# Attention: rounded and low probabilities side by side, one output product of 512 columns for each key block

### What does this kernel compute?

```python
def block(args):
    qn, qr = args
    sc = (jnp.einsum('bqhd,bkhd->bhqk', qn, k_nope) + jnp.einsum('bqhd,bkd->bhqk', qr, k_rope)) * scale
    p = jax.nn.softmax(sc, axis=-1)
    return jnp.einsum('bhqk,bkhd->bqhd', p.astype(v.dtype), v)
```

### What does the change do?

The two tiles `pT_hi` and `pT_lo` become one, with both parts of a key block beside each other. One product of 512 columns then yields the rounded part's sums in columns 0 to 255 and the low part's in columns 256 to 511, so a unit's output fills a PSUM bank. DVE adds `o_low` to the lower 64 rows of the first 256 columns, and in a second addition the lower 64 rows of the other 256; the second waits on a semaphore of the first. The upper rows of the last 256 columns (low times low) are no longer part of the sum.

```diff
+        def part_of(unit, part):
+            return pT[unit % 2][:, :, part, :]
...
-        pT_hi = [m.sb(f"pT_hi{s}", [P, 8, 2 * P], F32R) for s in range(2)]
-        pT_lo = [m.sb(f"pT_lo{s}", [P, 8, 2 * P], F32R) for s in range(2)]
+        pT = [m.sb(f"pT_hi_lo{s}", [P, 8, 2, 2 * P], F32R) for s in range(2)]
...
-        ps_unit = [(... else ps_o)[:, 0:2 * P] for u in range(UNITS)]
+        ps_unit = [(... else ps_o)[:, 0:4 * P] for u in range(UNITS)]
...
-                act.activation(o_low[:, unit % 2, :], ps_unit[unit][V_DIM:P, :], ACT.Copy).then_inc(o_low_copied, 1)
+                act.activation(o_low[:, unit % 2, :], ps_unit[unit][V_DIM:P, 0:2 * P], ACT.Copy).then_inc(o_low_copied, 1)
...
-                nc.vector.tensor_tensor(o_out[:, b % 2, o_cols(unit)], ps_unit[unit][0:V_DIM, :], o_low[:, unit % 2, :], ALU.add).then_inc(o_added, 1)
+                to = o_out[:, b % 2, o_cols(unit)]
+                nc.vector.tensor_tensor(to, ps_unit[unit][0:V_DIM, 0:2 * P], o_low[:, unit % 2, :], ALU.add).then_inc(o_summed, 1)
+                dve.wait_ge(o_summed, UNITS * i + unit + 1)
+                nc.vector.tensor_tensor(to, ps_unit[unit][0:V_DIM, 2 * P:4 * P], to, ALU.add).then_inc(o_added, 1)
...
-                    nc.tensor.matmul(ps_unit[unit], both, pT_hi[unit % 2][:, k, :], start=k == 0, stop=False)
-                    last = nc.tensor.matmul(ps_unit[unit], both, pT_lo[unit % 2][:, k, :], start=False, stop=k == nk - 1)
+                    last = nc.tensor.matmul(ps_unit[unit], both, pT[unit % 2][:, k, :, :].rearrange("p a t -> p (a t)"), start=k == 0, stop=k == nk - 1)
```

More of the change, by code:

```diff
@@ L734, in phase_attention @@
         QUERY_FREE_AFTER = {2: 2, 4: 6, 5: 8}
-        ps_unit = [(ps_q if u in IN_QUERY_BANK else ps_s[1][:, BLK:2 * BLK] if u == UNITS - 1 else ps_o)[:, 0:2 * P] for u in range(UNITS)]
+        ps_unit = [(ps_q if u in IN_QUERY_BANK else ps_s[1][:, BLK:2 * BLK] if u == UNITS - 1 else ps_o)[:, 0:4 * P] for u in range(UNITS)]
         u_loaded, count_loaded, d_stored = m.sem("b_u_loaded"), m.sem("b_count_loaded"), m.sem("b_d_stored")
@@ L750, in phase_attention @@
             m.sem("b_" + x) for x in ("o_done", "inv_done", "o_low_copied", "o_added"))
-        sums_turned = m.sem("b_sums_turned")
+        sums_turned, o_summed = m.sem("b_sums_turned"), m.sem("b_o_summed")
         o_stored = [m.sem(f"b_o_stored{s}") for s in range(2)]
@@ L908, in round_probsT @@
                     act.wait_ge(t_done, HALVES * i + 2 * n + h + 1)
-                    act.activation(pT_hi[unit % 2][half_place(n, h)], ps_t[h][:, :].rearrange("p (k t) -> p k t", t=P),
+                    act.activation(part_of(unit, 0)[half_place(n, h)], ps_t[h][:, :].rearrange("p (k t) -> p k t", t=P),
                                    ACT.Copy).then_inc(t_hi_done, 1)
@@ L1017, in rest_probsT @@
                     at = half_place(n, h)
-                    nc.vector.tensor_tensor(pT_lo[unit % 2][at], ps_t[h][:, :].rearrange("p (k t) -> p k t", t=P),
-                                            f32(pT_hi[unit % 2][at]), ALU.subtract).then_inc(t_lo_done, 1)
+                    nc.vector.tensor_tensor(part_of(unit, 1)[at], ps_t[h][:, :].rearrange("p (k t) -> p k t", t=P),
+                                            f32(part_of(unit, 0)[at]), ALU.subtract).then_inc(t_lo_done, 1)
             def invert_sums(i):
```

### What does the profiler show before the change?

The page is one execution under the profiler, slowest core; times in us unless marked ns, Lnnn a source line. Parts: engine busy times, 40 slices in busy tenths (PEclk is TensorE's granted clock), DMA queues, the critical chain, the costliest instruction groups (busy, mean ns, idle before and its releaser), DMA issues. The chain is left out here.

```text
span 1280.1 us, 21801 instructions
## 1 busy us (share of the span) xinstructions
PE 1172.6 (92%) x7334; PEld 1053.8 (82%) x7334; DVE 914.8 (71%) x1438; ACT 708.4 (55%) x1330; POOL 393.2 (31%) x525
## 2 busy tenths in 40 slices
PE   5999998899999999989999926999999999999980
PEld 4999997788888888877888815999999999999970
DVE  7755544678878788776566784777777777777777
ACT  4222222676777677662222333677766676676765
POOL 2322210166652000002112252333344334333356
PEclk9999999999999999989999967999999999999995
DMA  8244475833222013038555546888888888888758
GB/s 308 83 161 161 144 266 199 273 105 116 79 84 59 13 32 120 14 97 236 177 174 162 187 158 214 264 267 273 261 283 271 279 273 285 277 267 263 246 145 323
DMA packets 161597, 243.15 MB, mean 190 GB/s; under 512 B 13280, under 2 KB 123456, under 8 KB 161536
## 3 DMA queue, kind: packets, MB, share of 16 engines
q1 hardware_dynamic: 151456, 206.97, 48.6%
q0 software_dynamic: 10080, 35.40, 10.0%
HBM read 180.16 MB, written 62.18 MB: 189 GB/s over the span
## 5 line engine op out<-in xcount | busy, mean ns | idle before, releaser
L2428 PE MATMUL ps_gate_up<-xT_hi_lo,w_hi 128*128 128x384 f32 x889 | 259.2, 356 | 0.0
L2429 PE MATMUL ps_gate_up<-xT_hi_lo,w_lo 128*128 128x192 f32 x889 | 223.0, 251 | 0.0
L2429 PEld LDWEIGHTS ps_gate_up<-xT_hi_lo,w_lo 128*128 128x128 f32 x889 | 169.8, 191 | 0.6
L2428 PEld LDWEIGHTS ps_gate_up<-xT_hi_lo,w_hi 128*128 128x128 f32 x889 | 167.4, 188 | 0.7
L2310 DVE TENSOR_TENSOR w_lo<-w_raw,w_hi 128x2048 fp32r<-128x2048 f32 x63 | 143.8, 2283 | 0.0
L1010 DVE TENSOR_REDUCE neg_max<-ps_scores 128x1 f32<-128x1024 f32 (+1 forms) x80 | 97.8, 1222 | 47.6 <-PE ps_scores L76 47.5
L2105 POOL TENSOR_TENSOR d_wait_carrier<-d_zero 128x1 f32<-128x1 f32 x79 | 43.2, 547 | 262.6 <-PE ps_xT L2418 143.6
L909 ACT ACTIVATE pT_hi<-ps_probsT 128x512 fp32r<-128x512 f32 x160 | 88.1, 597 | 56.5 <-PE ps_probsT L1150 54.6
L2233 ACT ACTIVATE w_hi<-w_raw 128x2048 fp32r<-128x2048 f32 x62 | 118.3, 1909 | 0.0
L921 ACT ACTIVATE probs<-ps_scores,neg_max 128x512 f32<-128x512 f32 x160 | 109.0, 695 | 14.1 <-DVE neg_max L1010 11.4
L1018 DVE TENSOR_TENSOR pT_lo<-ps_probsT,pT_hi 128x512 fp32r<-128x512 f32 x160 | 102.2, 678 | 3.7 <-ACT pT_hi L909 3.6
(11 more groups left out here) (335 smaller groups left out, 3262.8 us busy)
## 6 DMA issues: line engine op xcount, KB each, us to landing
w_raw<-in_w_down SPq DMA_DIRECT2D x32, 1024.0 KB, 6.2
hen_windows_then_w_o_raw<-in_w_gate SPq DMA_DIRECT2D x16, 1024.0 KB, 5.0
hen_windows_then_w_o_raw<-in_w_up SPq DMA_DIRECT2D x16, 1024.0 KB, 5.2
w_raw<-in_w_gate SPq DMA_DIRECT2D x16, 1024.0 KB, 11.1
w_raw<-in_w_up SPq DMA_DIRECT2D x16, 1024.0 KB, 10.2
scratch_x<-x SPq DMA_DIRECT2D x24, 512.0 KB, 2.7
scratch_v<-v_out SPq DMA_DIRECT2D x12, 512.0 KB, 5.7
v_hi_lo<-scratch_v SPq DMA_DIRECT2D x8, 768.0 KB, 5.0
```

What stands on the lines that cost most here:

```text
L2428: nc.tensor.matmul(ps[:, 0:2 * N], w_hi[chunk][:, at], xT[:, k, :], start=k == 0, stop=False)
L2429: nc.tensor.matmul(ps[:, 0:N], w_lo[chunk][:, at], xT[:, k, 0:N], start=False, stop=False)
```

### What were the times without the change?

| what | value |
|---|---|
| median of 3 runs | 1282.96 us (1280.76 to 1284.75) |
| the profiled execution | 1281.94 us, span 1280.1 us |
| PE busy | 1172.6 us, 92% of the span |
| PE weight loads busy | 1053.8 us, 82% |
| DVE busy | 914.8 us, 71% |
| ACT busy | 708.4 us, 55% |
| first and last transpose of the attention | 228.4 and 560.2 us from the span's start |

### What happened to the run time?

The edit hardly moved the run time (+0.2%).

The changed kernel takes 1285.3 us (median of 22 runs, 1282.07 to 1287.34) against 1282.96 us before (22 runs, 1279.18 to 1285.64). The ratio is 1.002, with a 95% interval of 1.0014 to 1.0027: slower by 2.3 us, a small loss that is clear of the noise.

What follows compares the result with a forecast made beforehand. The prediction took TensorE to bound the attention stage: 1283.0 us before, minus 1.5 us gained by the wide product, plus 3.2 us of TensorE waits, made 1284.7 us, with 1280.5 to 1290 us expected eight times in ten.

Steps and rivals of the forecast that it cites:

- The gain of the wide product: On TensorE, one product replaces a pair for each of 320 key blocks: about 0.005 us each, 1.5 us gained, 3 at most.
- The cost of the addition: VectorE shifts 0.45 to 0.5 us per unit; TensorE waits at about three places a head pair, 3.2 us over four.
- The strongest way to the other side: In attention, half of 48 units pass the whole shift to TensorE: 11.5 us, kernel at 1293 us; slower was given 0.32.

### Why was the prediction right?

**The main cause.** The kernel became slower, by 2.3 us, because the second addition on VectorE costs TensorE more time than the wide product saves it. The product alone, with the second additions taken out, was 2.6 us faster than the kernel before. The kernel before with such a second addition in each unit was 5.0 us slower. Together that is +2.4 us. Both act on TensorE, which is busy 98 of 100 us in a stretch inside the attention.

**The time and the direction.** The forecast was 1284.7 us, slower but within 0.3%. It came out at 1285.3 us, at a ratio of 1.002. The direction follows from the right mechanism. That the time came within 0.6 us is partly luck: the gain was put 1.1 us too small and the cost 1.8 us too small, and these errors cancelled for the most part.

**The gain of the wide product was mis-sized.** It was put at 0.005 us for each of 320 key blocks, 1.5 us, with 3 us as the bound, since the same columns are streamed and only the distance between starts shrinks. (Worked out, 320 x 0.005 is 1.6 us and 320 x 0.01 is 3.2 us. The starts that were read, 0.23 us apart for the wide product and 0.24 us for a pair of narrow ones, gave 0.01 us, and half of that was taken without a reason.) With the second additions taken out it measured 2.6 us (0.8 to 2.7 thousandths of the kernel before, 1.0 to 3.5 us). At one place of four key blocks, eight narrow products took 1.04 us and four wide ones 1.01 us, which is 0.0075 us for a key block and 2.4 us for 320. The rows behind the forecast were rounded to 0.01 us, as much as the whole saving; a longer run of starts would have given the size.

**The cost of the addition was mis-sized too, and its mechanism held at two of three places.** The forecast said that VectorE would shift by 0.45 to 0.5 us for each unit of output (12 in each of four head pairs), that idle time behind most units would swallow this, and that TensorE would wait 0.3 to 0.4 us where the low probabilities (what rounding leaves of them) came late for the next transposes, at about three places in a head pair, together 0.8 us or 3.2 us over four pairs. VectorE shifted by 0.45 us, and there are three places. In the third pair they lie behind the sixth, the eighth and the last unit, where the time from TensorE's last scores product before it transposes the probabilities to its first product behind that grew by 0.26, 0.55 and 0.48 us. What failed is the step from a place to a pair: three waits of 0.3 to 0.4 us are 0.9 to 1.2 us, 3.6 to 4.8 us over four pairs, and the forecast put 0.8 and 3.2 us without a reason. With the addition alone 5.0 us were measured (3.5 to 6.8 us by the interval). And at the third place no low probabilities come late: the last unit's addition stands in front of the next pair's first maximum of scores, which starts 0.45 us later behind it, so the exponential is late and TensorE waits for the probabilities. The forecast did not have this path.

**Where an addition stands decides what it costs.** With the second addition kept only in five of a head pair's twelve units (the first four and the ninth), the kernel took 1280.71 us, 0.3 us more than with none; of the 9.0 us that these additions put on VectorE, its idle time before the maxima of scores took up 7.8 us. Kept only in the other seven, it took 1285.13 us, the changed kernel's time.

**The strongest way to the other side did not come about.** Half of the 48 units passing the whole shift on would have made 11.5 us; 5.0 us were measured for all. VectorE's idle time before the maxima of scores fell from 47.5 to 33.0 us, so 14.5 of the 21.6 us (48 x 0.45) that the additions put on it were swallowed.

**What else could have made the loss.** That the wide product itself costs time, or that the stages behind the attention do, fell with the product alone, which was faster. That the PSUM bank and the result are released later fell with a kernel that releases both before the second addition and still took 1289.31 us, 1.0049 of the kernel before. What stays open is how much of the cost comes from the wait between the two additions. With two additions that don't wait for each other, and part of the sum left out, the kernel took 1282.8 us, 1.0003 of the kernel before (0.999 to 1.0015): two head pairs of its trace say that the wait is about half of the cost, and the run times are too coarse to tell that from a quarter, its share of the shift.

### What carries over to other kernels?

When an instruction is put on an engine that isn't the bottleneck, look at each place where it will stand and not at the engine's busy share: VectorE's idle time swallowed two thirds of what these additions put on it, and they still cost 5.0 us. Follow everything that stands behind it on that engine: here a late maximum cost TensorE 0.48 us at one place, and late low parts 0.26 and 0.55 us at two others. A wider product that streams the same columns saves only the distance between starts, here about 0.008 us where one product replaces two; that is soon spent by a sum that must be finished elsewhere. The five additions of a head pair that stood in front of idle time left the gain as it was, and the seven others used up all of it and more.

### What did the runs show of the hardware?

The wait of one VectorE instruction on the one before it was not free. Two additions of 64x256 with no wait between them started 0.33 us apart, though each is shown with 0.41 us; with a semaphore from the first to the second it was 0.44 us. That is 0.11 us for each of 48 units, a quarter of the shift of 0.45 us. By the lengths of two head pairs it is about half of the cost, which fits idle time that swallows the first part of a shift. With the wait the second addition also read the first one's result, and without it it did not, so the 0.11 us belong to the two together.

The Trainium skill, "VectorE: DVE Perf Modes", section "The DRAIN you can't avoid", measured a chain of copies with a semaphore after each and with one after the last alone, and says "the semaphore costs nothing extra here". This case differs: 0.44 us against 0.33 us, where the second instruction waits for the semaphore of the first and reads its result. The same section of the Trainium skill says that a next op that is not held "starts earlier", before the one in front of it has run out; the trace agrees for the two additions with no wait (0.33 us after the start of one of 0.41 us).
